# Decoder block on eight cores: the input in eight transfers and the first weight chunk in three, each part converted as it lands

## The chip, the cores and the metric

The kernel runs on 8 cores of one Trainium2 chip. Each core computes 64 of the 512 tokens and reads all weights itself; no data goes between cores. The metric is the device time of the slowest core in microseconds. TensorE (PE) multiplies, VectorE (DVE), ScalarE (ACT) and GpSimd (POOL) do element work, and SyncE (SP) issues nearly all transfers from one queue.

## The reference

One layer of a decoder, 512 tokens by 1024 channels, all float32:

```
h = rmsnorm(x) * norm_mix_pre
q, k, v, gates ... = split(h @ w_in)                  # 17 slices
o_a = nsa_mixer(...); o_b = gla_mixer(...); o_c = moba_mixer(...)
merged = g0*(o_a @ w_a) + g1*(o_b @ w_b) + g2*(o_c @ w_c)
x = x + rmsnorm(merged @ w_out)
x = x + rmsnorm((silu(gate) * up) @ w_ffn_out),  gate, up = split(rmsnorm(x) @ w_ffn_in)
```

The change touches only the start: x is loaded, scaled by norm_mix_pre and multiplied by the first slices of w_in. The factor rsqrt(mean(x^2) + eps) of a token is computed beside that and multiplied onto the products later.

## The kernel before

**Input.** A core holds the context that its tokens see, transposed: xT has 8 parts (k = 0 to 7), each of 128 channels on the partitions by 512 tokens, 256 KB. It is loaded in pairs, four transfers of 512 KB on the semaphores x_in[0..3] (L430 to L434); the vector pre (norm_mix_pre, 4 KB) comes ahead of them.

**Two halves of each number.** Where precision matters, a product is made of three matmuls on a high and a low half of both operands. ScalarE writes the high half (rounded to the matmul's type), VectorE the low half, which is the number less its high half. For x these are hh and hl, one operation of each engine per part (L613 and L815). For a weight chunk they are hi(n) and lo(n) (L548 and L744), into two alternating slots, so that the third split chunk waits until TensorE has used the first.

**Weights.** All weights come as chunks of up to 512 KB in the order of TensorE's work, by fetch(c) on SP (L397). The first group, av, has three chunks: c = 0 and 1 hold the 272 columns for three parts of x each (128 x 816 numbers, 408 KB), c = 2 for two parts (128 x 544, 272 KB). Then come kc (c = 3, 512 KB), gk0, two of mg0, gk1, vc, three of ba, and so on. The first chunk is converted in three pieces as it is (L552 to L558 and L748 to L754), each with a count of its own (first_hi, first_lo), but all three wait for the whole transfer.

**The order at the start.** SP issues pre, x01, w0, x23, w1, x45, w2, x67, then the constants in shapes (400 KB), kc's chunk, small (245 KB), by_pair, the masks (pads, 272 KB) and the chunks from c = 4 on, each of these when its place in SBUF is free.

ScalarE walks k = 0 to 7 (L607). Ahead of k = 2 it converts chunk 0, ahead of k = 4 chunk 1; ahead of k = 4 and of k = 6 it squares two parts in place (squares, L565; a square overwrites xT and so waits for the low half and for GpSimd's copy). Chunk 2 and the last four squares follow in its main loop at c = 0 (L615), kc's chunk at c = 1.

VectorE goes the same way (L807): low halves, chunk 0 ahead of k = 2, chunk 1 ahead of k = 4, and add_squares (L766), which adds part after part of the squares, seven additions in a chain. One of them stands ahead of k = 4 and two ahead of k = 6; the low half of chunk 2, the last four additions and the low half of kc's chunk follow.

GpSimd makes hs, the 64 own tokens of each pair of parts (L460), later the bias tables from small and by_pair, then multiplies kd (L508), and then reads pads (L512).

TensorE does av by chunks (L1131): for each of 8 parts, 4 token tiles and 3 matmuls, 96 in all, 272 columns each. A part waits for hl of that part, in chunk 0 also for its own piece (first_lo), in chunks 1 and 2 for the whole split chunk. Then small products with a column of ones sum the squares over channels (L1270), behind all seven additions. Then comes kc, whose first matmul waits for both halves of its chunk. Behind kc TensorE waits for shapes (L1277).

Of the kernel before, what the change touches and what calls it, by code (L numbers as in the profile page):

```python
# [28 lines left out]
P = 128  # L29
# [3 lines left out]
NT, KD = SEQ // P, D // P  # L33
# [33 lines left out]
AV_W = 2 * P + 16  # L67
# [56 lines left out]
SLOT, BEFORE, _had = [], [], {}  # L124
# [66 lines left out]
def program(nc, wpack, x_features, x_tokens, x_own, pre_d, shapes_d, pads_d, small_d, by_pair_d, rows_d, out_d):  # L191
    with ExitStack() as ctx:
        def sem(name):
            return ctx.enter_context(nc.semaphore(name))
# [109 lines left out]

        x_in = [sem(f"x_in{k}") for k in range(KD // 2)]
        shapes_in, small_in, pads_in, pair_in = sem("shapes_in"), sem("small_in"), sem("pads_in"), sem("pair_in")
# [89 lines left out]
        def _(sp):  # L396
# [32 lines left out]
            sp.dma_start(pre, pre_d[:, :]).then_inc(x_in[0], 16)  # L429
            for k in range(0, KD, 2):  # L430
                sp.dma_start(xT[:, k:k + 2, :], x_features[k * P:(k + 2) * P, :].rearrange("(k p) n -> p k n", p=P)
                             ).then_inc(x_in[k // 2], 16)
                if k < 6:
                    fetch(k // 2)  # L434
            sp.dma_start(shapes[:, :], shapes_d[:, :]).then_inc(shapes_in, 16)
            fetch(3)
            sp.dma_start(small[:, :], small_d[:, :]).then_inc(small_in, 16)
            sp.dma_start(by_pair[:, :], by_pair_d[:, :]).then_inc(pair_in, 16)
            sp.dma_start(pads[:, :], pads_d[:, :]).then_inc(pads_in, 16)
            for c in range(4, N_CHUNKS):  # L440
                fetch(c)
            sp.wait_ge(out_ready, 1)
            for half in range(2):
# [4 lines left out]
        def _(pool):  # L448
# [11 lines left out]
            for k in range(0, KD, 2):  # L460
                pool.wait_ge(x_in[k // 2], 16 if k else 32)
                pool.tensor_tensor(hs[:, k:k + 2, :], xT[:, k:k + 2, OWN_AT:SEQ],
                                   pre[:, k:k + 2].unsqueeze(2).broadcast_to([P, 2, OWN]), ALU.mult).then_inc(h_own, 1)
# [76 lines left out]
        def _(sa):  # L540
# [6 lines left out]

            def hi(n):  # L548
                c = SPLITS[n]
                if c == 0:  # L550
                    landed(sa, c)
                    for k in range(3):  # L552
                        mine = slice(AV_W * k, AV_W * k + AV_W)
                        if k == 2:
                            sa.wait_ge(first_hi, 2)
                        sa.activation(split_of(c)[0][:, mine], raw[SLOT[c]][:, mine], ACT.Copy
                                      ).then_inc(w_hi if k == 2 else first_hi, 1)
                    return  # L558
                landed(sa, c)
                split_slot_free(sa, c)  # L560
                n = width(c)
                by = rstd[:, CHUNKS[c][1]:CHUNKS[c][1] + 1] if CHUNKS[c][0] == "xt" else 1.0
                sa.activation(split_of(c)[0][:, 0:n], raw[SLOT[c]][:, 0:n], ACT.Copy, scale=by).then_inc(w_hi, 1)  # L563
# [43 lines left out]
            for k in range(KD):  # L607
                if k in (2, 4):
                    hi(k // 2 - 1)
                if k in (4, 6):  # L610
                    squares((k - 4, k - 3))
                sa.wait_ge(x_in[k // 2], 32 if k < 2 else 16)
                sa.activation(hh[:, k, :], xT[:, k, :], ACT.Copy, scale=pre[:, k:k + 1]).then_inc(h_hi, 1)  # L613

            for c in range(N_CHUNKS):  # L615
                for n in SPLIT_AT.get(c, ()):
                    hi(n)
                if c == FIRST["av"]:
                    squares(range(4, KD))
                g, kth = CHUNKS[c][0], KTH[c]  # L620
# [115 lines left out]
        def _(ve):  # L736
# [6 lines left out]

            def lo(n):  # L744
                c = SPLITS[n]
                high, low = split_of(c)
                if c == 0:
                    for k in range(3):  # L748
                        mine = slice(AV_W * k, AV_W * k + AV_W)
                        ve.wait_ge(first_hi, k + 1) if k < 2 else ve.wait_ge(w_hi, 1)  # L750
                        ve.tensor_tensor(low[:, mine], raw[SLOT[c]][:, mine], high[:, mine].bitcast(F32),  # L751
                                         ALU.subtract).then_inc(first_lo, 1)
                    ve.wait_ge(first_lo, 3)
                    ve.engine_nop().then_inc(w_lo, 1)  # L754
                    return
# [51 lines left out]
            for k in range(KD):  # L807
                if k in (2, 4):
                    lo(k // 2 - 1)
                if k == 4:  # L810
                    add_squares((1,))
                if k == 6:
                    add_squares((2, 3))
                ve.wait_ge(h_hi, k + 1)
                ve.scalar_tensor_tensor(out=hl[:, k, :], in0=xT[:, k, :], scalar=pre[:, k:k + 1],  # L815
                                        in1=hh[:, k, :].bitcast(F32), op0=ALU.mult, op1=ALU.subtract).then_inc(h_lo, 1)

            for c in range(N_CHUNKS):
                for n in SPLIT_AT.get(c, ()):
                    lo(n)  # L820
                if c == FIRST["av"]:
                    add_squares(range(4, KD))
                g, kth = CHUNKS[c][0], KTH[c]
# [677 lines left out]
```

## Time and profile before

| | |
|---|---|
| median of 3 runs | 290.49 us (290.2 to 290.5) |
| the profiled execution | 290.7 us |
| its span, slowest core (5) | 288.9 us; the cores 286.4 to 288.9 |
| busy share PE / DVE / ACT / POOL | 91% / 38% / 29% / 15% |
| moved by DMA | 84.45 MB, 292 GB/s mean |

The span goes from the first to the last instruction of a core; the profiled execution's own time is 1.8 us longer. Busy shares are means over the whole span. At the start TensorE has nothing to do and VectorE and ScalarE are busy, so this stage is read from the timelines and not from the shares. In a row of the timeline several like operations can be merged: the first number is the start of the first, the second the time to the end of the last, xN their count.

### The profile page before, as it was taken

How to read it: one execution, taken by the hardware profiler on the slowest of the kernel's cores; microseconds unless marked ns; L12 is line 12 of the kernel's file. 1: busy time of each engine (PE TensorE's matmuls, PEld its weight loads, DVE VectorE, ACT ScalarE, POOL GpSimd, SP SyncE). 2: the span in 40 equal slices, each digit the busy share in tenths (PEclk: the TensorE clock that was granted, in tenths of full speed). 3: DMA queues.
4: the chain of work that ended last, by engine and by line, in shares of the span. 5: the costliest groups of instructions: out<-in, count | busy, mean ns of one | idle time of the engine just before them, and what ended most of it. 6: DMA issues, size and time to landing. Idle time of an engine off the chain costs nothing.

```text
span 288.9 us, 4179 instructions; the slowest of 8 cores (286.4 to 288.9 us)
## 1 busy us (share of the span) xinstructions
PE 263.5 (91%) x1570; PEld 159.5 (55%) x1570; DVE 111.2 (38%) x226; ACT 82.5 (29%) x147; POOL 43.7 (15%) x96
## 2 busy tenths in 40 slices
PE   0599999999998999999899999999769999999961
PEld 0599858667756987666588635454223333353310
DVE  0776654688585445124121187631512000000002
ACT  2784156040033242011521044746102311110000
POOL 1014927538700001000000000300000000000000
PEclk9999999999999999999999999999799999999999
DMA  5999996989999989999878999899999999999951
GB/s 117 278 357 323 309 332 205 276 241 287 275 307 337 343 272 285 317 344 343 282 200 241 298 317 317 279 310 327 337 348 343 347 280 324 340 343 347 346 181 36
DMA packets 24808, 84.45 MB, mean 292 GB/s; under 512 B 3354, under 2 KB 3484, under 8 KB 24772
## 3 DMA queue, kind: packets, MB, share of 16 engines
q1 hardware_dynamic: 23716, 82.12, 88.4%
q0 software_dynamic: 1072, 2.05, 2.7%
q8 instruction: 13, 0.21, 0.3%
q14 instruction: 7, 0.06, 0.1%
HBM read 83.75 MB, written 0.41 MB: 291 GB/s over the span
## 4 chain that ended last, share of the span: by engine, by line
PE 66%; issue 22%; DVE 5%; DMA 3%; ACT 2%; POOL 0%; SPq 0%; POOLq 0%; DVEq 0%
PE bank L1084 63%; DMA w_raw<-wpack 3%; PE bank L1237 2%; ACT cv L588 1%; DVE kx L859 1%; DVE ckT L850 1%; DVE mrg L1037 1%; DVE mtmp L1034 1%; ACT L708 0%; POOL stat L530 0%; DVE probs L805 0%; ACT probs L596 0%; DVE x L1076 0%; DVE mrg L1028 0%; ACT junk L717 0%
## 5 line engine op out<-in xcount | busy, mean ns | idle before, releaser
L1084 PE MATMUL bank<-w_raw,h_own 128*64 128x512 f32 (+2 forms) x368 | 76.4, 553 | 0.2 <-ACT h_own L722 0.2
L1084 PEld LDWEIGHTS bank<-w_raw,h_own 128*64 128x64 f32 x368 | 25.6, 136 | 37.4 <-issue 33.2
L1084 PE MATMUL bank<-h_hi,w_lo 128*128 128x512 f32 x80 | 31.8, 398 | 1.3 <-ACT cv L588 0.7
L1084 PE MATMUL bank<-w_hi,h_lo 128*128 128x272 f32 (+1 forms) x64 | 23.2, 363 | 10.2 <-DVE w_lo L751 10.2
L1084 PE MATMUL bank<-h_hi,w_hi 128*128 128x512 f32 x80 | 31.2, 390 | 0.0
L1084 PE MATMUL bank<-h_lo,w_hi 128*128 128x512 f32 x80 | 31.2, 390 | 0.0
L763 DVE TENSOR_TENSOR w_lo<-w_raw,w_hi 128x1024 fp32r<-128x1024 f32 (+2 forms) x16 | 20.1, 1259 | 28.5 <-ACT w_hi L563 28.4
L1084 PE MATMUL bank<-w_lo,h_hi 128*128 128x272 f32 (+1 forms) x64 | 22.6, 353 | 0.0
L1084 PE MATMUL bank<-w_hi,h_hi 128*128 128x272 f32 (+1 forms) x64 | 22.6, 352 | 0.0
L1084 PE MATMUL bank<-w_raw,act 128*64 128x512 f32 x88 | 20.4, 599 | 2.3 <-DMA w_raw<-wpack 2.3
L1084 PEld LDWEIGHTS bank<-w_hi,h_lo 128*128 128x128 f32 x64 | 13.0, 203 | 13.9 <-issue 12.0
L563 ACT ACTIVATE w_hi<-w_raw 128x1024 fp32r<-128x1024 f32 (+2 forms) x16 | 16.3, 1021 | 12.0 <-PE bank L1084 12.0
L1084 PEld LDWEIGHTS bank<-h_hi,w_lo 128*128 128x128 f32 x80 | 15.0, 188 | 7.3 <-issue 4.3
L1067 DVE TENSOR_TENSOR act<-silu,bank 128x256 f32<-128x256 f32 (+1 forms) x6 | 2.4, 399 | 37.5 <-ACT silu L733 37.5
L1084 PEld LDWEIGHTS bank<-h_hi,w_hi 128*128 128x128 f32 x80 | 15.0, 188 | 3.2
L1084 PEld LDWEIGHTS bank<-h_lo,w_hi 128*128 128x128 f32 x80 | 15.0, 188 | 2.9
L530 POOL TENSOR_TENSOR stat<-stat,minus_half 128x1 f32<-128x1 f32 x3 | 1.7, 554 | 96.2 <-DVE stat L1071 61.6
L596 ACT ACTIVATE probs<-probs,stat 128x512 f32<-128x512 f32 x12 | 8.6, 714 | 23.0 <-DVE stat L787 23.0
L1084 PEld LDWEIGHTS bank<-w_raw,act 128*64 128x64 f32 x88 | 5.8, 136 | 15.6 <-issue 8.2
L582 ACT ACTIVATE ev<-bank,stat 128x512 f32<-128x512 f32 (+1 forms) x7 | 4.6, 657 | 31.8 <-PE bank L1084 31.8
L1084 PEld LDWEIGHTS bank<-w_hi,h_hi 128*128 128x128 f32 x64 | 12.9, 201 | 1.3
L1084 PEld LDWEIGHTS bank<-w_lo,h_hi 128*128 128x128 f32 x64 | 13.0, 202 | 1.1
(229 smaller groups left out, 354.4 us busy)
## 6 DMA issues: line engine op xcount, KB each, us to landing
w_raw<-wpack SPq DMA_DIRECT2D x142, 512.0 KB, 12.8
xT<-x_features SPq DMA_DIRECT2D x4, 512.0 KB, 10.3
w_raw<-x_tokens SPq DMA_DIRECT2D x4, 512.0 KB, 6.6
w_raw<-wpack SPq DMA_DIRECT2D x2, 420.0 KB, 17.1
w_raw<-wpack SPq DMA_DIRECT2D x2, 408.0 KB, 8.3
skewed<-near_bias POOLq DMA_DIRECT2D x16, 48.0 KB, 7.2
shapes<-shapes SPq DMA_DIRECT2D x1, 400.0 KB, 12.5
w_raw<-wpack SPq DMA_DIRECT2D x1, 280.0 KB, 18.2
```

Source lines behind the costliest of these rows:

```text
L563: sa.activation(split_of(c)[0][:, 0:n], raw[SLOT[c]][:, 0:n], ACT.Copy, scale=by).then_inc(w_hi, 1)
L582: sa.activation(ev[:, n % 2, 0:n_cols], single_bank(g)[:, 0:n_cols], ACT.Copy, scale=by).then_inc(ev_full, 1)
L588: sa.activation(dst[:, t, :], bank[t][:, 0:dst.shape[2]], ACT.Copy, scale=rstd[:, t:t + 1]).then_inc(v_out[g], 1)
L596: sa.activation(probs[:, t % 4, :], probs[:, t % 4, :], ACT.Exp, bias=stat[:, 40 + t:41 + t], scale=-1.0, accum_out=stat[:, 52 + t:53 + t] ...
L763: ve.tensor_tensor(low[:, 0:n], raw[SLOT[c]][:, 0:n], high[:, 0:n].bitcast(F32), ALU.subtract).then_inc(w_lo, 1)
L850: ve.tensor_tensor(ckT[:, m, :], bank[m][:, :], rrow[:, :], ALU.mult).then_inc(ck_out, 1)
L859: ins = ve.tensor_tensor(kx[64 * odd:64 * odd + 64, int(end == "vc"), :, 32 * grp:32 * grp + 32], src, by, ALU.mult)
L1034: ve.tensor_tensor(mtmp[:, cols], single_bank(end)[:, cols], sig[:, b, cols], ALU.mult).then_inc(single_out[end], 1)
L1037: link(ve.tensor_tensor(mrg[:, cols], mrg[:, cols], mtmp[:, cols], ALU.add))
L1067: ve.tensor_tensor(act[:, 4 * f:4 * f + q, :], silu[:, f % 2, 0:q, :], by_tile(bank[3][:, 0:P * q])[:, 1], ALU.mult).then_inc(f_act, 1)
L1084: return te.matmul(out, lhs, rhs, start=start, stop=stop, skip_group_check=True)
L1237: last = te.transpose(bank[2 - y][:, P * kt:P * kt + P], probs[:, t % 4, P * kt:P * kt + P], ident)
```

## The change

x comes in eight transfers of one part each, with one semaphore each. The first weight chunk comes in three transfers, one for each part that it belongs to; the first two have semaphores of their own (first_in). ScalarE and VectorE convert piece k of it right behind part k, and chunk 1 behind part 3. The squares on ScalarE stand one by one ahead of parts 5, 6 and 7, and the other five at c = 0. Of the additions on VectorE one stands ahead of part 7, the other six at c = 0. SP issues kc's chunk ahead of shapes, and pads behind the first chunk of ba. GpSimd's pairs wait for two semaphores.

The new order on SP is pre, x0, w0a, x1, w0b, x2, w0c, x3, w1, x4, x5, w2, x6, x7, kc's chunk, shapes, small, by_pair, the chunks 4 to 9, pads, the rest.

```diff
@@ -302,7 +302,8 @@

             return ap.rearrange("p (q a i) -> p a q i", a=2, i=OWN)

-        x_in = [sem(f"x_in{k}") for k in range(KD // 2)]
+        x_in = [sem(f"x_in{k}") for k in range(KD)]
+        first_in = [sem(f"first_in{k}") for k in range(2)]
         shapes_in, small_in, pads_in, pair_in = sem("shapes_in"), sem("small_in"), sem("pads_in"), sem("pair_in")
         w_in = [sem(f"w_in{n}") for n in range(FLIGHT)]
         w_hi, w_lo = sem("w_hi"), sem("w_lo")
@@ -427,18 +428,22 @@
                     sp.dma_start(raw[s][:, :], x_tokens[P * t:P * t + P, :]).then_inc(w_in[c % FLIGHT], 16)

             sp.dma_start(pre, pre_d[:, :]).then_inc(x_in[0], 16)
-            for k in range(0, KD, 2):
-                sp.dma_start(xT[:, k:k + 2, :], x_features[k * P:(k + 2) * P, :].rearrange("(k p) n -> p k n", p=P)
-                             ).then_inc(x_in[k // 2], 16)
-                if k < 6:
+            for k in range(KD):
+                sp.dma_start(xT[:, k, :], x_features[k * P:(k + 1) * P, :]).then_inc(x_in[k], 16)
+                if k < 3:
+
+                    mine = slice(AV_W * k, AV_W * k + AV_W)
+                    sp.dma_start(raw[SLOT[0]][:, mine], wpack[0, :, mine]).then_inc(first_in[k] if k < 2 else w_in[0], 16)
+                if k in (3, 5):
                     fetch(k // 2)
+            fetch(3)
             sp.dma_start(shapes[:, :], shapes_d[:, :]).then_inc(shapes_in, 16)
-            fetch(3)
             sp.dma_start(small[:, :], small_d[:, :]).then_inc(small_in, 16)
             sp.dma_start(by_pair[:, :], by_pair_d[:, :]).then_inc(pair_in, 16)
-            sp.dma_start(pads[:, :], pads_d[:, :]).then_inc(pads_in, 16)
             for c in range(4, N_CHUNKS):
                 fetch(c)
+                if c == FIRST["ba"]:
+                    sp.dma_start(pads[:, :], pads_d[:, :]).then_inc(pads_in, 16)
             sp.wait_ge(out_ready, 1)
             for half in range(2):
                 sp.dma_start(out_d[:, 512 * half:512 * half + 512], x1[OWN * half:OWN * half + OWN, :]).then_inc(stored, 16)
@@ -458,7 +463,8 @@
             pool.wait_ge(zeros_ready, 2)

             for k in range(0, KD, 2):
-                pool.wait_ge(x_in[k // 2], 16 if k else 32)
+                pool.wait_ge(x_in[k], 16 if k else 32)
+                pool.wait_ge(x_in[k + 1], 16)
                 pool.tensor_tensor(hs[:, k:k + 2, :], xT[:, k:k + 2, OWN_AT:SEQ],
                                    pre[:, k:k + 2].unsqueeze(2).broadcast_to([P, 2, OWN]), ALU.mult).then_inc(h_own, 1)
             pool.wait_ge(x_ms, 1)
@@ -545,11 +551,11 @@
                 ins.then_inc(act_chain, 1)
                 sa.wait_ge(act_chain, chain[0])

-            def hi(n):
+            def hi(n, pieces=()):
                 c = SPLITS[n]
                 if c == 0:
-                    landed(sa, c)
-                    for k in range(3):
+                    for k in pieces:
+                        sa.wait_ge(first_in[k], 16) if k < 2 else landed(sa, c)
                         mine = slice(AV_W * k, AV_W * k + AV_W)
                         if k == 2:
                             sa.wait_ge(first_hi, 2)
@@ -605,18 +611,18 @@
                                   ACT.Copy).then_inc(t_out, 1)

             for k in range(KD):
-                if k in (2, 4):
-                    hi(k // 2 - 1)
-                if k in (4, 6):
-                    squares((k - 4, k - 3))
-                sa.wait_ge(x_in[k // 2], 32 if k < 2 else 16)
+                if k in (5, 6, 7):
+                    squares((k - 5,))
+                sa.wait_ge(x_in[k], 16 if k else 32)
                 sa.activation(hh[:, k, :], xT[:, k, :], ACT.Copy, scale=pre[:, k:k + 1]).then_inc(h_hi, 1)
+                if k < 4:
+                    hi(k // 3, (k,))

             for c in range(N_CHUNKS):
                 for n in SPLIT_AT.get(c, ()):
                     hi(n)
                 if c == FIRST["av"]:
-                    squares(range(4, KD))
+                    squares(range(3, KD))
                 g, kth = CHUNKS[c][0], KTH[c]
                 end = GROUP_END.get(c)
                 if end in ("av", "cv"):
@@ -741,17 +747,18 @@
                 ins.then_inc(dve_chain, 1)
                 ve.wait_ge(dve_chain, chain[0])

-            def lo(n):
+            def lo(n, pieces=()):
                 c = SPLITS[n]
                 high, low = split_of(c)
                 if c == 0:
-                    for k in range(3):
+                    for k in pieces:
                         mine = slice(AV_W * k, AV_W * k + AV_W)
                         ve.wait_ge(first_hi, k + 1) if k < 2 else ve.wait_ge(w_hi, 1)
                         ve.tensor_tensor(low[:, mine], raw[SLOT[c]][:, mine], high[:, mine].bitcast(F32),
                                          ALU.subtract).then_inc(first_lo, 1)
-                    ve.wait_ge(first_lo, 3)
-                    ve.engine_nop().then_inc(w_lo, 1)
+                    if 2 in pieces:
+                        ve.wait_ge(first_lo, 3)
+                        ve.engine_nop().then_inc(w_lo, 1)
                     return
                 n = width(c)
                 ve.wait_ge(w_hi, SPLIT_NO[c] + 1)
@@ -805,21 +812,19 @@
                     ve.tensor_scalar(probs[:, t % 4, :], probs[:, t % 4, :], by, None, ALU.mult).then_inc(s_prob, 1)

             for k in range(KD):
-                if k in (2, 4):
-                    lo(k // 2 - 1)
-                if k == 4:
+                if k == 7:
                     add_squares((1,))
-                if k == 6:
-                    add_squares((2, 3))
                 ve.wait_ge(h_hi, k + 1)
                 ve.scalar_tensor_tensor(out=hl[:, k, :], in0=xT[:, k, :], scalar=pre[:, k:k + 1],
                                         in1=hh[:, k, :].bitcast(F32), op0=ALU.mult, op1=ALU.subtract).then_inc(h_lo, 1)
+                if k < 4:
+                    lo(k // 3, (k,))

             for c in range(N_CHUNKS):
                 for n in SPLIT_AT.get(c, ()):
                     lo(n)
                 if c == FIRST["av"]:
-                    add_squares(range(4, KD))
+                    add_squares(range(2, KD))
                 g, kth = CHUNKS[c][0], KTH[c]
                 end = GROUP_END.get(c)
                 if end == "av":
```

## Rows read from the trace of the kernel before

**Rows 1.** Chain that ended last, first pieces: start us, us, what.

```profile
1.67 7.45 DMA w_raw<-wpack
...
10.19 20.97 PE bank L1084 x130
```

**Rows 2.** Cores: span, mean granted TensorE clock.

```profile
core 0: 288.2 us, clock 0.992
...
core 5: 288.9 us, clock 0.992
core 6: 287.8 us, clock 0.990
```

**Rows 3.** Timeline of TensorE, core 5: start us, us, engine, line, operation, out<-in, count.

```profile
10.19 0.57 PE L1084 MATMUL bank<-w_hi,h_lo 128*128 128x272 f32 x1 [10.19 <-DVE w_lo L751]
...
24.29 0.95 PE L1084 MATMUL bank<-ones,xT 128*128 128x1 f32 x8
25.15 0.47 PE L1084 MATMUL bank<-h_hi,w_lo 128*128 128x512 f32 x1
```

**Rows 4.** Timelines of TensorE, ScalarE and GpSimd, core 0.

```profile
25.09 0.48 PE L1084 MATMUL bank<-h_hi,w_lo 128*128 128x512 f32 x1
...
12.27 0.89 ACT L563 ACTIVATE w_hi<-w_raw 128x816 fp32r<-128x816 f32 x1
...
16.07 0.52 POOL L462 TENSOR_TENSOR h_own<-xT,stat 128x128 f32<-128x128 f32 x1 [1.61 <-DMA xT<-x_features]
```

**Rows 5.** Timelines of TensorE, ScalarE and GpSimd, core 6.

```profile
26.25 0.48 PE L1084 MATMUL bank<-h_hi,w_lo 128*128 128x512 f32 x1
...
12.88 0.87 ACT L563 ACTIVATE w_hi<-w_raw 128x816 fp32r<-128x816 f32 x1
...
16.06 0.45 POOL L462 TENSOR_TENSOR h_own<-xT,stat 128x128 f32<-128x128 f32 x1 [1.02 <-DMA xT<-x_features]
```

**Rows 6.** Timeline of VectorE, core 5, 17.4 to 25 us.

```profile
17.43 1.49 DVE L770 TENSOR_TENSOR xT<-xT 128x512 f32<-128x512 f32 x2
18.84 1.40 DVE L815 SCALAR_TENSOR_TENSOR h_lo<-xT,stat,h_hi 128x512 fp32r<-128x512 f32 x2
20.17 0.71 DVE L763 TENSOR_TENSOR w_lo<-w_raw,w_hi 128x544 fp32r<-128x544 f32 x1
20.80 3.07 DVE L770 TENSOR_TENSOR xT<-xT 128x512 f32<-128x512 f32 x4
23.79 1.22 DVE L763 TENSOR_TENSOR w_lo<-w_raw,w_hi 128x1024 fp32r<-128x1024 f32 x1
```

**Rows 7.** Timeline of ScalarE, core 5, first 22 us.

```profile
6.69 1.33 ACT L613 ACTIVATE h_hi<-xT,stat 128x512 fp32r<-128x512 f32 x2 [4.66 <-DMA xT<-x_features]
9.14 1.21 ACT L556 ACTIVATE w_hi<-w_raw 128x272 fp32r<-128x272 f32 x3 [1.11 <-DMA w_raw<-wpack]
...
11.90 0.89 ACT L563 ACTIVATE w_hi<-w_raw 128x816 fp32r<-128x816 f32 x1
12.69 1.14 ACT L570 ACTIVATE xT<-xT 128x512 f32<-128x512 f32 x2
15.34 1.34 ACT L613 ACTIVATE h_hi<-xT,stat 128x512 fp32r<-128x512 f32 x2 [1.51 <-DMA xT<-x_features]
...
19.40 2.18 ACT L570 ACTIVATE xT<-xT 128x512 f32<-128x512 f32 x4
```

**Rows 8.** Timeline of GpSimd, core 5.

```profile
17.42 0.95 POOL L462 TENSOR_TENSOR h_own<-xT,stat 128x128 f32<-128x128 f32 x1 [1.64 <-DMA xT<-x_features]
...
58.64 2.80 POOL L508 TENSOR_TENSOR kd<-kd,gkT 128x896 f32<-128x896 f32 x1 [4.40 <-ACT kd L647]
```

**Rows 9.** DMA issues: out<-in, engine, operation, count, KB each, median us to landing.

```profile
xT<-x_features SPq DMA_DIRECT2D x4, 512.0 KB, 10.3
...
stat<-norm_pre SPq DMA_DIRECT2D x1, 4.0 KB, 1.8
```

**Rows 10.** Windows, TensorE of core 5: us, busy (instructions), granted clock, DMA share, GB/s.

```profile
206.00:207.00 1.00, 1.00 (x6) 0.50 1.03 348
...
211.00:212.00 1.00, 1.00 (x8) 1.00 1.12 344
```

## The prediction

> **What bounds the kernel now.** I read the chain of waits first. It starts with the transfer of the first weight chunk and then stays on TensorE [rows 1]: after its first matmul at 10.19 us TensorE hardly pauses until far behind the stage that the change touches. So the start matters, and a microsecond lost or won there can reach the end. The cores table comes second, because the metric is the slowest core: core 5 has the longest span, 288.9 us, then core 0 with 288.2 and core 6 with 287.8 [rows 2]. Third, TensorE's own timeline gives the two fixed points of the stage [rows 3 to 5]. On core 5 the 96 matmuls of av run from 10.19 to 24.29 without a gap, then come the sums of squares, and kc, the first long group, starts at 25.15. On core 0 kc starts at 25.09, on core 6 at 26.25. What follows kc to the end of the span is 263.75, 263.1 and 261.55 us: almost one constant, so I treat the end as kc's start plus that. Fourth, VectorE [rows 6]: on core 5 it works without a pause from 17.43 to 25.01 (23.79 + 1.22), and kc's first matmul comes 0.14 us behind the end of its low half. So on this core kc already has two releasers that come together: TensorE out of av and sums, and VectorE's row of work behind the last part of x. That is the reading on which the forecast turns. ScalarE and GpSimd last: they show when parts of x and w landed [rows 7, 8].
>
> **What the change does to the first matmul.** Now TensorE waits for 512 KB of x and 408 KB of w: 6.69 (x usable) and 9.14 (w usable) on ScalarE [rows 7]. After it, x0 and a third of w0 are enough, 392 KB. Landing times I place by bytes, as their order up to the last part of x is the same 3136 KB. Between 9.14 and 17.42, where x6 and x7 land [rows 7, 8], 2216 KB arrive (three x pairs, w1, w2): 268 KB/us. So 392 KB are there 120 / 268 = 0.45 us ahead of the 512 KB, at 6.2; x0 at 5.7. The high halves: x0's 0.67 us (1.34 for two) ends at 6.4, the third of w0 0.4 us (1.21 for three) at 6.85 [rows 7]. The low halves follow on VectorE: x0 0.67 from 6.45, the third of w0 0.4 us, done at about 7.6; TensorE starts at 7.75, 2.4 us earlier. Av took 14.1 us on core 5 [rows 3]; with no new stall it would end at 21.85. For stalls: x1 and the second third are needed at about 10.4, when 784 KB have landed, which is the place between 512 KB (6.69) and 920 KB (9.14): covered.
>
> **What is late next.** The sums wait for all seven additions of squares, kc for the low half behind them, and there the change rearranges. Before, VectorE had done three of its seven additions ahead of the conversions of x6 and x7; after it, one, ahead of x7's. Six stand behind the last conversion and the low half of w2. From the start of x7's low half to kc: 0.665 (two took 18.84 to 20.17), w2 0.63, six additions of 0.75 (four took 20.80 to 23.79) 4.5, kc's low half 1.22, and 0.14 to the matmul [rows 3, 6]: 7.15 us. Before it was 25.15 - 19.5 = 5.65; the 1.5 us are the two more additions.
>
> When does x7's low half start? ScalarE, behind w1's high half, now runs x4, a square, x5, a square, x6, a square, x7 in a fixed order. Prices: w1 0.79 (11.90 to 12.69), a part of x 0.67, a square 0.545 (2.18 for four) [rows 7]. VectorE adds the low half of x6 (0.665) and the one addition (0.70; two took 17.43 to 18.84 [rows 6]) ahead of x7's. If ScalarE is what holds, x7's low half starts 0.79 + 3 x 0.67 + 2 x 0.545 + 0.05 + 1.37 = 5.3 us behind the start of w1's high half, and kc 12.45 behind it. The landing holds where a part of x is later than its turn.
>
> - Core 0: w1 starts at 12.27, x6 and x7 landed at 16.07, early enough [rows 4]. kc at 24.7, was 25.09: 0.4 earlier.
> - Core 6: w1 at 12.88, x landed at 16.06 [rows 5]. kc at 25.3, was 26.25: 0.95 earlier.
> - Core 5: here x4 and x5 come late, at 15.34 [rows 7], and x7 at 17.42 [rows 8]. x4 at 14.4 by bytes; x4 and its square to 15.6, x5 to 16.3, square to 16.8, x6 (16.5) to 17.5, on VectorE x6 and the addition to 18.85; kc at 18.85 + 7.15 = 26.0, was 25.15: 0.85 later.
>
> TensorE is ready for the sums at 21.85 and for kc about 0.9 us later [rows 3]; on all three cores VectorE is the later. So of the 2.4 us won at the first matmul, TensorE stands still for most ahead of the sums.
>
> **The other edits.** SP issues six more transfers ahead of x7. The x transfers take a median 10.3 us from issue to landing [rows 9], so a queue is standing, and six issues of some half microsecond hide behind it; without that cover x7 is late by up to 3 us. Shapes now lies behind kc's chunk and no longer ahead of it: kc's high half is not wanted by ScalarE before all squares, past 20 us, and shapes not before the end of kc; nothing. Pads moves behind the first ba chunk; its reader on GpSimd stands behind the multiply that begins at 58.64 [rows 8]; nothing, and a loss only if it slipped by some 40 us. That later chunks land 0.9 us earlier buys nothing at first, as kc's start is the last thing waited for. GpSimd waits for two semaphores instead of one per pair, at no cost: it works 0.95 us on the last [rows 8] and only the squares wait for it. First thirds of w0 are rows of 1088 bytes instead of 3264; no row shows such a transfer. From below the price is nothing (bytes are the same), from above the 1.8 us from issue to landing of the 4 KB transfer [rows 9], for each. I take nothing, being nearest to the queued rows: the six transfers behind the first one landed 2624 KB in 10.7 us, and six times 1.8 would alone be 10.8.
>
> The Trainium skill, DMA: Bandwidth & Descriptors, section Measured (HBM→SBUF, 128 partitions, SWDGE, issued from GpSimd), asks to batch transfers to 1 MiB or more, and its section Anatomy of one DMA puts a fixed cost of about 2.0 us on each; that speaks against splitting. By it six more transfers in a row would be an estimated 12 us. The 1.8 us of the 4 KB transfer agrees with that for one alone, the queued ones do not.
>
> **Sum.** Shifts of +0.85, -0.4 and -0.95 on the three cores that reach kc late and have the longest spans: a mean of -0.2. The profiled execution took 290.7 (span 288.9 and 1.8 around it), the median of the runs shown is 290.49, so profile and runs agree within 0.2. Which core has the late x need not be the same in another execution, so I take the mean: 290.49 - 0.2 = 290.3.
>
> **Rivals.**
> - *The gain comes through.* If parts of half the size land earlier than by bytes, VectorE's row moves with them: 1 us earlier gives about 289.2 (0.2 and 1), and the limit is TensorE's 2.4 us, 288.1. For it: on core 5 the order of landings is uneven (x4 and x5 at 15.34, only 2.1 us ahead of x6 and x7 [rows 7, 8]), so a smaller part could slip through. Against: the last byte of x has the same bytes ahead of it. 0.34.
> - *Slower: the late x on the slowest core.* If core 5 keeps its late landing, its 0.85 goes straight to the metric: 291.3. It decides from the point where x7 lands later than about 16.6 on a core whose rest is 263.75, and costs one for one from there. For it: core 5 is already at the point where both releasers meet; against: cores 0 and 6 have x7 at 16.07. 0.18.
> - *Slower: each transfer costs queue time.* Six more at 0.15 us put x7 0.9 later on every core, near 291.2; all six in series at 1.8, 301. The queued rows speak against it. 0.06. The fixed cost that the Trainium skill states, in DMA: Bandwidth & Descriptors, section Anatomy of one DMA, is this rival.
> - *The clock.* TensorE now stands before the sums for 1 to 2.5 us. Later in this kernel, at 206, the granted clock shows 0.50, the lower level (1.2 GHz), with 6 instructions in a microsecond against 8 at 1.00 [rows 10], and what stands ahead of it is a stretch of waits. Some 3 us at that pace would cost 1; with the forecast's 0.2 that is 291.3. In the slower chance with 0.02.
> - *It does not do what it says.* If thirds and halves land together, TensorE's start stays near 10; av then ends by 24.3 and VectorE's row still sets kc, within 0.3 of now. It shares the forecast's time.
>
> **Numbers.** Forecast, with the case just named, 0.40: 290.3. Differences under 0.2% (0.58 us) can't be told from none. Gain 0.34, slower 0.26 in all. Faster than 289.9: 0.35; within: 0.40; slower than 291.1: 0.25. Both signs are likely, so the likeliest case's own range is 289.9 to 291.0; the 8-in-10 range reaches into the gain as far as 288.8 and into the late x as far as 291.6.
>
> **What would show it.** First matmul at about 7.75 instead of 10.19. Av's matmuls done at about 22, then TensorE idle with VectorE's additions as releaser, up to the sums at 23 to 24.7. Six additions in one run behind w2's low half. kc 0.14 behind its low half on every core, and within 1 us of where it was. From kc to the end 261.5 to 264 as now. The prediction is wrong if kc starts at 23 or sooner on the slow cores, if x7 lands far from 16 to 17.4, or if the stretch behind kc changes.

## The result and the profile after

The changed kernel takes 292.79 us, the median of four runs (292.55 to 292.94). The kernel before takes 290.5 in the same session. The ratio is 1.0076, with a 95% interval of 1.0055 to 1.0098: slower by 2.2 us. The forecast was 290.3 with a range up to 291.6, so it missed both the sign and the range.

In some executions of any kernel here one die runs at a lower clock; such runs are left out of every comparison of times, and of the two traces taken in one (w0 whole, first, and kc first with the later waits filled) only the start and the cores of the other die are read.

The profiled execution took 292.78 us, with a span of 291.0. First the cores (span, mean granted clock), which answer to [rows 2]:

```profile
core 0: 286.3 us, clock 0.990
...
core 3: 289.4 us, clock 0.986
...
core 5: 291.0 us, clock 0.989
core 6: 287.4 us, clock 0.988
```

Core 5 is still the slowest, with a span 2.1 us longer than before. Core 0 has even become shorter by 1.9. So the cores did not all move the same way: the mean of the eight spans goes from 287.5 to 287.9, and the metric takes the longest.

The chain of waits of core 5 (start, us, what) begins in another place than before [rows 1]:

```profile
4.96 8.62 DMA xT<-x_features
...
15.89 0.72 ACT h_hi L617
16.64 0.75 DVE h_lo L818
...
23.39 0.70 DVE xT L777
...
24.23 1.02 PE bank L1089 x8
```

It started with the first weight chunk and went to TensorE at 10.19. Now it runs from a transfer of x through ScalarE and VectorE and reaches TensorE only at the sums, at 24.23. What TensorE wins by its earlier start lies off the chain.

The timeline of TensorE on core 5 (start, us, engine, line, operation, out<-in, count, and the idle time ahead with its releaser) answers to [rows 3]:

```profile
8.50 0.56 PE L1089 MATMUL bank<-w_hi,h_lo 128*128 128x272 f32 x1 [8.50 <-DVE w_lo L757]
...
22.57 0.29 PE L1089 MATMUL bank<-w_hi,h_hi 128*128 128x272 f32 x1
24.23 1.02 PE L1089 MATMUL bank<-ones,xT 128*128 128x1 f32 x8 [1.37 <-DVE xT L777]
25.36 0.68 PE L1089 MATMUL bank<-h_hi,w_lo 128*128 128x512 f32 x1
```

The first matmul comes 1.7 us earlier than before, av's last matmul begins at 22.57, and then TensorE stands idle for 1.37 us until VectorE's last addition of squares. kc starts at 25.36, 0.21 later than before. Between av and kc TensorE has then done nothing but the sums, eight matmuls of one column. The last row holds a second hint: kc's first matmul takes 0.68 us here and took 0.47 before.

VectorE on core 5 shows why TensorE waits [rows 6]:

```profile
16.64 0.75 DVE L818 SCALAR_TENSOR_TENSOR h_lo<-xT,stat,h_hi 128x512 fp32r<-128x512 f32 x1 [0.38 <-ACT h_hi L617]
17.31 0.89 DVE L777 TENSOR_TENSOR xT<-xT 128x512 f32<-128x512 f32 x1
18.12 0.74 DVE L818 SCALAR_TENSOR_TENSOR h_lo<-xT,stat,h_hi 128x512 fp32r<-128x512 f32 x1
18.79 0.71 DVE L770 TENSOR_TENSOR w_lo<-w_raw,w_hi 128x544 fp32r<-128x544 f32 x1
19.42 4.66 DVE L777 TENSOR_TENSOR xT<-xT 128x512 f32<-128x512 f32 x6
24.00 1.22 DVE L770 TENSOR_TENSOR w_lo<-w_raw,w_hi 128x1024 fp32r<-128x1024 f32 x1
```

From the low half of x7 (18.12) VectorE works without a pause up to 25.22, and kc follows 0.14 later: 7.24 us in all, of which the six additions are 4.66. This row of work sets kc's start; TensorE's earlier start can't reach it.

ScalarE shows that the conversions do start as the parts land [rows 7]:

```profile
5.09 0.72 ACT L617 ACTIVATE h_hi<-xT,stat 128x512 fp32r<-128x512 f32 x1 [3.05 <-DMA xT<-x_features]
7.46 0.43 ACT L562 ACTIVATE w_hi<-w_raw 128x272 fp32r<-128x272 f32 x1 [1.65 <-DMA w_raw<-wpack]
```

The first part of x is converted at 5.09 (6.69 before) and the first third of w0 at 7.46 (9.14 before), where the prediction had 5.7 and 6.4: the small transfer of w is already the late one.

Then the windows of TensorE on core 5 (stretch, us, busy and instructions, granted clock, DMA share, GB/s), a view that the argument had used only for the end of the kernel [rows 10]:

```profile
24.00:25.00 1.00, 0.77 (x7) 1.00 1.04 369
25.00:26.00 1.00, 0.89 (x5) 0.72 1.01 324
26.00:27.00 1.00, 1.00 (x4) 0.50 0.99 357
...
28.00:29.00 1.00, 1.00 (x4) 0.57 1.06 368
29.00:30.00 1.00, 1.00 (x6) 1.00 0.89 278
```

Behind the idle stretch the granted clock falls to 0.50, which is 1.2 GHz instead of 2.4, and TensorE does four matmuls in a microsecond instead of six. It happens on cores 3, 4 and 5. From kc's start to the small matmuls that follow it (the next fixed point) core 5 takes 32.61 - 25.36 = 7.25 us and core 0, whose clock stays up, 30.94 - 25.29 = 5.65; before, core 5 took 30.77 - 25.15 = 5.62. The fall is worth 1.6 us on each core that has it:

```profile
32.61 0.38 PE L1089 MATMUL bank<-stat,shapes 64*128 64x1 f32 x2
```

The transfers, by their issue lines (out<-in, queue, count, KB each, median us to landing), answer to [rows 9]:

```profile
xT<-x_features SPq DMA_DIRECT2D x8, 256.0 KB, 7.5
...
w_raw<-wpack SPq DMA_DIRECT2D x3, 136.0 KB, 6.3
```

And GpSimd's last multiply, which waits for x6 and x7, shows when x7 has landed, on core 5 and on core 0 [rows 4, 8]:

```profile
16.72 0.93 POOL L468 TENSOR_TENSOR h_own<-xT,stat 128x128 f32<-128x128 f32 x1 [1.35 <-DMA xT<-x_features]
```

```profile
16.53 0.40 POOL L468 TENSOR_TENSOR h_own<-xT,stat 128x128 f32<-128x128 f32 x1 [1.61 <-DMA xT<-x_features]
```

Core 5 has lost its late x (it was 17.42), and core 0 is 0.46 later (it was 16.07); core 6 is 0.64 later, 16.70 for 16.06 [rows 5]. Because landings wander between cores like this, the experiments are read by means over all eight cores:

| kernel | x7 landed | first matmul | kc starts | clock falls at 24 to 30 us | ratio to before |
|---|---|---|---|---|---|
| before | 15.76 | 9.77 | 24.79 | 0 cores | 1 |
| after | 16.48 | 7.99 | 25.19 | 3 | 1.0076 |
| after, wait filled | 16.64 | 7.96 | 25.34 | 0 | 1.0030 |
| after's transfers alone | 16.66 | 10.14 | 25.32 | 0 | none |
| after's order alone | 16.07 | 9.45 | 25.61 | 2 | 1.0072 |
| the same, wait filled | 16.09 | 9.42 | 26.27 | 0 | 1.0035 |
| after, x in pairs | 16.40 | 9.15 | 25.84 | 3 | none |
| after, w0 whole, first | 15.94 | 9.61 | 24.83 | 0 | none |
| after, w0 whole, second | 15.84 | 9.46 | 24.62 | 1 | 1.0014 |
| constants alone | 16.07 | 9.74 | 24.87 | 0 | 0.9993 |
| kc first | 16.58 | 7.94 | 22.48 | 0 | 0.9968 |
| kc first, later waits filled | 16.34 | 7.78 | 22.23 | 0 | 0.9967 |

### The profile page after: what moved, and what is told of

It reads as the page before. It is cut to its first block, busy times and chain, and to the rows that moved or that the text cites. A ratio compares the mean times of both kernels' runs of the same rounds, so it can differ in the third digit from the quotient of the medians.

```text
span 291.0 us, 4189 instructions; the slowest of 8 cores (285.3 to 291.0 us)
## 1 busy us (share of the span) xinstructions
PE 264.3 (91%) x1570; PEld 159.8 (55%) x1570; DVE 113.0 (39%) x226; ACT 82.5 (28%) x147; POOL 44.6 (15%) x96
## 4 chain that ended last, share of the span: by engine, by line
PE 61%; issue 23%; DVE 7%; DMA 3%; ACT 3%; SPq 1%; POOL 0%; POOLq 0%; DVEq 0%
PE bank L1089 57%; DMA xT<-x_features 3%; PE bank L1242 2%; DVE xT L777 2%; ACT cv L594 1%; DVE kx L864 1%; DVE ckT L855 1%; SPq L432 1%; DVE mrg L1042 1%; DVE mtmp L1039 1%; ACT h_hi L617 0%; SPq L436 0%; ACT L714 0%; POOL stat L536 0%; DVE probs L812 0%
## 5 line engine op out<-in xcount | busy, mean ns | idle before, releaser
L1089 PE MATMUL bank<-h_hi,w_lo 128*128 128x512 f32 x80 | 32.6, 408 | 2.2 <-issue 0.8
L1089 PE MATMUL bank<-h_lo,w_hi 128*128 128x512 f32 x80 | 31.9, 399 | 0.0
```

The lines of the kernel that those rows point to most:

```text
L1089: return te.matmul(out, lhs, rhs, start=start, stop=stop, skip_group_check=True)
```

## The experiments

Two theories stood against each other. *The clock*: TensorE's new idle stretch lets the granted clock fall on some cores, and that is most of the loss. *Late kc*: x7 lands later and VectorE has more to do behind it, so kc starts later, and the clock is an accident.

### The wait filled with idle matmuls

```
 if end == "av":
     ...
+    for _ in range(12):
+        mm(bank[7][:, 0:AV_W], hh[:, 0, 0:P], hh[:, 0, 0:AV_W], True, True)
     te.wait_ge(x_sq_sum, KD - 1)
```

> The changed kernel, with 12 more matmuls of 272 columns (into a bank that nobody reads before it is overwritten) ahead of TensorE's wait for the sums of squares: 1.5 us of work in a stall of 1.66 us. Clock theory (most of the loss is the granted clock that falls behind that stall on some cores): kc still starts at about 25.4, the granted clock is 1.00 on all eight cores from 24 to 34 us, kc takes 5.6 us on each, and the time falls by 1.3 to 1.8 us to 291.0 to 291.5. Chain theory (the loss is the later start of kc and what follows it, the clock is only a symptom): the time stays within 0.4 of 292.8.

The ratio is 1.0030 (1.0011 to 1.0049), which does not overlap with 1.0055 to 1.0098 of the change. TensorE's timeline on core 5, from the fillers to kc:

```profile
22.06 1.67 PE L1089 MATMUL bank<-h_hi 128*128 128x272 f32 x12
23.57 0.97 PE L1089 MATMUL bank<-ones,xT 128*128 128x1 f32 x8
24.72 0.47 PE L1089 MATMUL bank<-h_hi,w_lo 128*128 128x512 f32 x1 [0.17 <-DVE w_lo L770]
```

and its windows (columns as above):

```profile
25.00:26.00 1.00, 1.00 (x6) 1.00 1.03 327
26.00:27.00 1.00, 1.00 (x6) 1.00 0.93 345
```

The twelve matmuls compute nothing that is used, VectorE's low half still releases kc, and kc's mean start is even 0.15 later than in the change. Yet the clock stays at 1.00 on all eight cores, and (1.0076 - 1.0030) x 290.5 = 1.3 us come back (some 0.5 to 2.2, an estimate from the two intervals). So the clock costs about 1.3 of the 2.2 us, and 0.9 remains, for which the table has a kc that starts 25.34 - 24.79 = 0.55 later than before. Both theories hold a part. The fillers also went along with fewer falls near 206: seven cores have one between 200 and 222 us in the trace of before, five in the change and two here. The last experiment shows no gain from mending those.

### The transfers alone, in the order of before

The semaphores and transfers of the change stay; the order on ScalarE and VectorE goes back.

```
-if k in (5, 6, 7):
-    squares((k - 5,))
+if k in (2, 4):
+    hi(k // 2 - 1, (0, 1, 2))
+if k in (4, 6):
+    squares((k - 4, k - 3))
 ...
```

> The transfers, constants and GpSimd of the changed kernel, with the conversions, squares and additions in the order of the kernel before (first chunk ahead of part 2, squares in pairs, three additions ahead of x6 and x7). Clock theory: TensorE starts at 9.5 to 10.5, av then runs into the sums without a stall over 0.5 us, no core falls to the lower clock there, x7 lands as late as in the changed kernel (16 to 17 us), kc at 24.5 to 25.3; time 290.2 to 291.0. Transfer theory (six more transfers delay the whole input, and that is the loss): 291.8 to 293.

Its two runs took 290.71 and 291.15 us, too few for a ratio. The trace says more: the first matmul is at 10.14 in the mean, no core has a pause ahead of the sums, no clock falls, and still x7 lands 0.9 later than before and kc starts 0.53 later. So the transfers make kc later even in the order of before.

### The order alone, with the transfers of before

```
-for k in range(KD):
-    sp.dma_start(xT[:, k, :], ...).then_inc(x_in[k], 16)
+for k in range(0, KD, 2):
+    sp.dma_start(xT[:, k:k + 2, :], ...).then_inc(x_in[k // 2], 16)
```

and w0 in one transfer; ScalarE and VectorE keep the changed order.

> The transfers, constants and semaphores of the kernel before, with the conversions, squares and additions in the order of the changed kernel (six of seven additions behind the last conversion). Clock theory: TensorE starts at 9 to 10.5, av ends at 23 to 24.5, VectorE's row ends at about the same time, the stall ahead of the sums is under 0.8 us on most cores, few cores or none fall to the lower clock; time 290.0 to 291.2. Order theory (the two additions moved behind x7 are the loss whatever TensorE does): kc 1 us later than before on every core, time 291.3 to 292.3.

The ratio is 1.0072 (1.0055 to 1.0090), 292.63 us. This missed what the clock theory had expected. The order alone makes a loss of the same size, on a path of its own: x6 and x7 now land as a pair, both conversions stand behind the pair and six additions behind them, and kc's mean start is 25.61. TensorE pauses ahead of the sums on four cores and the clock falls on two of these, as on core 6:

```profile
23.58 1.02 PE L1083 MATMUL bank<-ones,xT 128*128 128x1 f32 x8 [1.33 <-DVE xT L771]
24.72 0.47 PE L1083 MATMUL bank<-h_hi,w_lo 128*128 128x512 f32 x1
```

```profile
25.00:26.00 1.00, 1.00 (x5) 0.76 0.96 346
26.00:27.00 1.00, 1.00 (x4) 0.50 1.07 354
```

So TensorE's early start is not what is needed for a fall: the first matmul is at 9.45 here. VectorE's row behind the pair, with the six additions in it, makes the pause: its last addition releases the sums.

### The same with the wait filled

```
+    for _ in range(12):
+        mm(bank[7][:, 0:AV_W], hh[:, 0, 0:P], hh[:, 0, 0:AV_W], True, True)
```

> The kernel with the transfers of before and the new order of conversions and additions (292.6 us), with the 12 filling matmuls ahead of TensorE's wait for the sums. Clock theory: no core falls to the lower clock at 24 to 30 us, and 292.6 becomes 290.8 to 291.5, as with the changed kernel itself; where TensorE comes late and has no stall the filling costs up to 1.5 us on that core, so not all comes back. Chain theory (two more additions behind x7 delay kc, and that is the whole loss): 292.2 or more.

The falls are gone on all eight cores. The ratio is 1.0035 (0.9998 to 1.0072): the middle is 1.1 us better than without the fillers, but the interval reaches up to 1.0072, so by itself this run settles nothing. The fillers also do harm here: kc's mean start slips from 25.61 to 26.27, because on cores where TensorE comes late the twelve matmuls are in the way. kc 1.5 us later than before would be 1.005, inside the interval.

### x in pairs, w0 in thirds

```
-sp.dma_start(xT[:, k, :], ...).then_inc(x_in[k], 16)
+if k % 2 == 0:
+    sp.dma_start(xT[:, k:k + 2, :], ...).then_inc(x_in[k // 2], 16)
```

> The changed kernel, with x in four transfers of pairs again and the first weight chunk in three. If the thirds of w0 cost the queue its time: last part of x at 16.4 or later in the mean of the cores. If the eight transfers of x do: 15.7 to 16.0. If neither (the number of transfers is not what moved the landing, and 15.8 against 16.5 is chance of two executions): both kernels between 15.7 and 16.6 without order. TensorE starts at 7.8 to 9; time 291.5 to 293.

One run, of 294.52 us, is too few for a ratio. x7 lands at 16.40, as in the change with eight transfers (16.48). kc's mean start is 25.84, 0.65 later than in the change, and three cores lose the clock. So eight transfers of x cost no landing time that shows, and they help: x6 and its conversion no longer wait for x7.

### x in eight, w0 in one transfer

```
-if k < 3:
-    mine = slice(AV_W * k, AV_W * k + AV_W)
-    sp.dma_start(raw[SLOT[0]][:, mine], wpack[0, :, mine]).then_inc(...)
-if k in (3, 5):
+if k in (1, 3, 5):
     fetch(k // 2)
```

> The changed kernel, with the first weight chunk in one transfer again (behind x1); x stays in eight. In the changed kernel GpSimd sees the last part of x at 16.5 us in the mean of the eight cores, in the kernel before at 15.8. If the three short-rowed transfers of w0 cost the queue its time: back at 15.7 to 16.0. If each further transfer of x costs it: 16.4 or later. TensorE starts at 8.5 to 10 either way; the time of one run is 291.5 to 293, with falls of the clock on some cores.

Of this execution only the start is read. The same kernel a second time, with times:

> The changed kernel with the first weight chunk in one transfer, timed (its profile so far: x landed at 15.9 us, TensorE began at 8.7 to 10.4, no core fell to the lower clock, kc at 24.8 in the mean as before). If the thirds, through the earlier start, the 0.5 us on the landing of x and the stall that follows from both, are what makes the change slower: 290.2 to 291.2, a ratio under 1.003. If the order of conversions and additions is the loss whatever the start (as in the kernel with that order and the old transfers, 292.6): 291.8 to 292.8.

x7 lands at 15.94 and 15.84, as before. GpSimd on core 5 of the second:

```profile
15.89 0.40 POOL L463 TENSOR_TENSOR h_own<-xT,stat 128x128 f32<-128x128 f32 x1 [1.69 <-DMA xT<-x_features]
```

The six kernels with w0 whole lie between 15.76 and 16.09 with a mean of 15.96, and the six with w0 in thirds between 16.34 and 16.66 with a mean of 16.52: the two groups don't touch. With the thirds x7 lands 0.55 us later. It is not that all behind them is late: by the landing of each transfer, in the mean over the cores, w1, which follows w0 and x3, lands at 11.68 in the five kernels with thirds and x in eight and at 11.65 in the two with w0 whole; x4, the next one, lands at 13.13 instead of 12.54. So the delay arises behind w1, and no run shows what makes it. With w0 whole, kc's mean start is 24.83 in the first execution (before: 24.79) and 24.62 in the second. There the pause is 0.66 on one core, 0.26 and 0.11 on two and absent on five, and the ratio is 1.0014 (0.9991 to 1.0037). Core 0, the one with 0.66, still lost its clock:

```profile
25.00:26.00 1.00, 1.00 (x5) 0.98 0.97 357
26.00:27.00 1.00, 1.00 (x4) 0.50 1.01 343
```

The middle of that interval is a loss of 0.4 us, and no loss at all lies inside it. The fillers together with w0 whole were not tried.

### The constants alone

In the kernel before, shapes is issued behind the fourth weight chunk, pads behind the first ba chunk.

> The kernel before with the order of the constants alone changed: shapes behind kc's chunk, pads behind the first chunk of ba. If nothing there is on the path: first matmul at 9 to 11, last part of x at 15.7 to 16.2 us in the mean of the cores, no fall of the clock at 24 to 30 us, and a ratio of 1.000 within its interval (290.2 to 290.8). If the constants' place matters (shapes late behind kc, or the weights that now land earlier): off by more than 0.6 us to either side.

The ratio is 0.9993 (0.9970 to 1.0016), kc's mean start 24.87 against 24.79. No effect of this part of the change shows.

### kc ahead of the sums

If VectorE's row sets kc, kc's low half should not stand at the end of it. Its split moves ahead of the last four additions (and, on ScalarE, of the last three squares), the split of the next chunk, gk0, moves one chunk ahead, and the sums move behind kc's first four parts.

```
+SPLIT_AT[1].remove(3)
+SPLIT_AT[3].remove(4)
+SPLIT_AT.setdefault(2, []).append(4)
 ...
-    add_squares(range(2, KD))
+    add_squares((1, 2, 3))
+    lo(3)
+    add_squares((4, 5, 6, 7))
 ...
+if g == "kc" and k == 4:
+    ...
+    te.wait_ge(x_sq_sum, KD - 1)
+    for t in range(NT):
+        last = mm(bank[6][:, t:t + 1], xT[:, KD - 1, P * t:P * t + P], ones[:, :], t == 0, True)
+    last.then_inc(sums_done, 1)
```

> The changed kernel, with kc's chunk converted ahead of the last squares and additions, and the sums of squares taken by TensorE in the middle of kc (behind four of its eight parts), gk0's chunk converted ahead of the scaling of av. If what stands behind the stall is VectorE's row of additions: kc starts at 22 to 23 without a stall over 0.6 us, the sums at about 25.2, no clock fall, kc's last matmul ends near 29, and the end comes 1.5 to 2.3 us earlier than in the kernel before: 288.2 to 289.0. If the end is held by the weight stream and not by this stage: within 0.5 of 290.5 though kc is early.

The ratio is 0.9968 (0.9949 to 0.9986), 289.65 us: faster than both kernels. TensorE on core 5 goes from av into kc with no pause, and the sums come when they are ready:

```profile
22.19 0.40 PE L1095 MATMUL bank<-h_hi,w_lo 128*128 128x512 f32 x1
...
24.93 0.98 PE L1095 MATMUL bank<-ones,xT 128*128 128x1 f32 x8
25.77 0.49 PE L1095 MATMUL bank<-h_hi,w_lo 128*128 128x512 f32 x1
```

No core loses its clock in this stage. The fixed point behind kc, in the mean over the cores, comes 1.1 us earlier than before (29.36, was 30.43), and the time is 0.9 us shorter: a gain of that size does reach the end.

### The later falls of the clock filled too

The kernel before has a clock of 0.50 near 206 [rows 10], and so has the one just shown. Seven matmuls whose result nobody reads are added: three go into the waits at 203 to 205 us, ahead of that fall, and four around 214 to 217 us, where other cores have one. The first three are these.

```
+if q % 2 == 0:
+    for _ in range(2 if q == 0 else 1):
+        mm(bank[1][:, 0:512 if q == 0 else 256], ident, shapes[:, 0:512 if q == 0 else 256], True, True)
 te.wait_ge(m_merged, q // 2 + 1)
```

> The kernel that takes kc ahead of the sums (289.65 us), with filling matmuls also in the stalls at 203 to 205 us (ahead of the transposes of the merged branches) and at 214 to 217 us (around the norm behind the output projection), where the granted clock falls on most cores. If the lower clock there costs what it costs at the start: clock 1.00 from 203 to 221 on all cores and 288.0 to 289.0. If the weight stream holds the end there, so that TensorE only catches up with it: clock 1.00 and still 289.3 to 290.0.

The clock is mended and the time is not: 0.9967 (0.9945 to 0.9990). Windows of core 5 of the kernel above (kc first) and, under them, of this one:

```profile
205.00:207.00 2.00, 2.00 (x8) 0.50 1.11 326
```

```profile
205.00:207.00 2.00, 2.00 (x12) 1.00 1.01 324
```

Twelve instructions in two microseconds instead of eight, and no gain shows in the time; the two intervals leave room for some 0.8 us either way. A reason would be that from 200 us on the weights arrive no sooner. The waits of TensorE's weight loads behind 200 us (us in total, times, longest) fit that on core 5, first of kc first, then of this kernel:

```profile
PEld bank L1095 <- DMA w_raw<-wpack: 1.6, 5, 0.4
```

```profile
PEld bank L1095 <- DMA w_raw<-wpack: 8.4, 11, 2.2
```

There TensorE waits 6.8 us more. But core 6, which has the same fall in kc first and not in this kernel, does not:

```profile
PEld bank L1095 <- DMA w_raw<-wpack: 7.6, 11, 1.4
```

```profile
PEld bank L1095 <- DMA w_raw<-wpack: 7.2, 10, 1.5
```

Over cores 2 to 7 these waits are 5.9 us in the mean in kc first and 6.7 here. So it is not shown that the stream of weights takes back what the clock gives. The DMA share does not tell either: it is 1.11 and 1.01 in those windows, and 0.99 to 1.06 at 24 to 29 us. What the times show is this: a fall costs 1.6 us a core at 25 us, and mending the falls between 200 and 222 us, which five cores of kc first have, brings nothing that can be seen.

## Why the prediction was wrong

What it had right, by its own steps:

- VectorE as what is late next: 7.24 us from the low half of x7 to kc, against 7.15 worked out; six additions in one run; kc within 1 us of where it was on cores 0, 5 and 6.
- The pause ahead of the sums, named as 1 to 2.5 us: 1.37 to 1.38 idle on six cores, 0.5 and 0.6 on two.
- The constants at nothing: 0.9993.
- That six more transfers need not hurt x itself: x in eight lands like x in four. The Trainium skill, DMA: Bandwidth & Descriptors, section Anatomy of one DMA, puts about 2.0 us of fixed cost, mostly for the completion, on a transfer that GpSimd issues. On SP's queue here such a cost does not add up from one transfer to the next, as in the estimate of 12 us that the prediction works out from it: four more of x move the landing from 15.76 (before) to 15.84 and 15.94 (w0 whole).
- That the late x is not tied to core 5: there it landed at 16.72 instead of 17.42.

What failed:

1. *The pause was priced at nothing.* The prediction saw TensorE stand still ahead of the sums and counted the pause only as lost gain. It knew from [rows 10] that such a stretch can be followed by 0.50, but kept that in a rival of 0.02. It belonged in the sum: three cores of eight lost 1.6 us each, and since the metric is the slowest core, one is enough. Worth 1.3 us by the fillers. With it fell the sum's last step, the end as kc's start plus 261.5 to 264 us: on core 5 that stretch was 263.75 and became 265.6, on core 0, whose clock held, 261.0. The rival's own price (1.0) was near; its chance was not. The row read, near 206, was also a poor place to learn the price from, since mending the falls there shows no gain.
2. *"I take nothing" for the thirds of w0.* With them x7 lands 0.55 us later. The row that it leaned on holds whole parts of x and whole chunks of w, and none with such rows. The rival with 0.15 for each of six transfers expected 0.9; the runs showed 0.55 for the two of w0 and nothing for the four of x. Whether the shorter rows (1088 bytes instead of 3264) or the number of transfers make it was not tried apart, and as w1 behind the thirds is not late, the mechanism stays open. Where the landing enters the working shows on core 0: the prediction let ScalarE go from w1 to x4 without a wait, and ScalarE stood idle 1.16 us for x4:

```profile
11.70 0.89 ACT L569 ACTIVATE w_hi<-w_raw 128x816 fp32r<-128x816 f32 x1 [0.79 <-DMA w_raw<-wpack]
13.75 0.72 ACT L617 ACTIVATE h_hi<-xT,stat 128x512 fp32r<-128x512 f32 x1 [1.16 <-DMA xT<-x_features]
```

3. *Three cores taken for eight.* On cores 0, 5 and 6 kc moved by +0.20, +0.21 and -0.83, a mean of -0.14 where -0.2 was forecast. That the means agree is in part luck, as the terms were -0.4, +0.85 and -0.95: core 0 came 0.6 later than worked out and core 5 0.6 earlier. Over all eight cores it moved by +0.40. The three were picked because they were late in one execution; the other five had 24.37 in the mean before and 25.09 after. If the thirds' 0.55 passes on to kc, the mean without them is +0.40 - 0.55 = -0.15; the two executions with w0 whole show +0.04 and -0.17. So what the sum lacked in kc's start was, within their spread, the term of step 2.
4. *TensorE's start at 7.75* came at 8.50 on core 5 and 7.99 in the mean. This changed nothing, since VectorE's row set kc.

In all: about 1.3 us of clock and 0.9 us besides make the 2.2 us. The 0.9 has an interval of 0.3 to 1.4 and holds the 0.55 by which kc is later in the table; what the rest of it is, if it is anything, stays open.

Why the clock falls on one core and not on another with the same pause is open too. Over the changed kernel, the order alone, x in pairs and w0 whole (second), 21 cores have an idle stretch of 0.43 to 1.38 us ahead of the sums, and the clock falls on nine of them; cores 0 to 2 of the change idle as long as cores 3 to 5 and keep it. No core without such a stretch lost its clock at 24 to 30 us in any kernel here. Behind the stretch stand the one-column matmuls of the sums each time; without it they are not followed by a fall (before, and both kernels with the wait filled). The Trainium skill, TensorE: Matmul & The Clock Gate, section HAM oscillation — how this bites in real kernels, tells of matmul groups that start at the lower clock because of the DMA wait ahead of them. Here the wait is for VectorE, and the traces show it as a risk: 1.37 us ahead of the sums was followed by 0.50 on core 5 and not on core 0.

## What to carry to other kernels

An earlier start of the busiest engine is worth nothing if another engine's row of work sets the next group: find that row first, and shorten or reorder it, as kc ahead of the sums did (0.9 us ahead of the kernel before). A new pause of TensorE ahead of a stretch that it bounds is a cost to put into the sum (here up to 1.6 us a core), and a dozen matmuls whose result nobody reads can show in one experiment whether the clock is the cause; where TensorE comes late to the wait they cost time (kc 25.61 to 26.27). Splitting transfers so that rows stay whole cost no landing time that shows here; with one split across its rows the last part of x landed 0.55 us later, for a reason that stays open.

## What the runs showed of the hardware

- A fall of the granted clock from 1.00 to 0.50 for some 3 us, behind an idle stretch of as little as 0.66 us and the one-column matmuls of the sums: six matmuls a microsecond became four. Nine of 21 cores with such a stretch had it.
- Falls of the same depth between 200 and 222 us, on five cores, cost nothing that shows: a ratio of 0.9968 with them and 0.9967 without, with room for some 0.8 us either way.
- Three transfers with rows of 1088 bytes in place of one with rows of 3264, with the same 408 KB in all, went along with a last part of x that landed 0.55 us later (15.96 and 16.52, six kernels each), though w1, shortly behind them, landed no later (11.65 and 11.68).
